# One block of mLSTM, S5, dilated attention, memory attention and experts: where the S5 parameters, the weight pieces and the memory's split are made

### What is the reference?

```python
def reference(x, mem, ...):                                  # x 1024 x 1024, mem 256 x 1024
    proj = rms_norm(x, norm_mix) @ w_in
    m_u, m_o, m_i, m_f, s_u, a_q, a_k, a_v = split(proj)
    y_m = mlstm_mixer(m_u, m_o, m_i, m_f, ...)
    y_s = rms_norm(s5_mixer(s_u, a_re, a_im, log_dt, b, c, ...), s5_out_norm)
    y_a = rms_norm(dilated_attention(a_q, a_k, a_v, rel_bias), attn_out_norm)
    x = x + concatenate([y_m, y_s, y_a]) @ w_out
    x = x + memory_cross_attention(rms_norm(x, norm_xattn), rms_norm(mem, norm_mem), w_q, w_kv, w_o)
    x = x + hier_moe(rms_norm(x, norm_ffn), ...)             # 32 experts, top 2
    return rms_norm(x, final_norm)

def s5_mixer(u, ...):                                        # parameters, independent of u
    dt = exp(log_dt); mag = exp(a_re * dt)
    ab = mag * (cos(a_im * dt), sin(a_im * dt))              # complex
    b_bar = (ab - 1) / a * b
    # state[t] = ab * state[t-1] + b_bar @ u[t];  y = Re(c @ state) + d * u
    z = gelu(y); return z * sigmoid(z @ w_glu + b_glu)

def memory_cross_attention(xn, memn, w_q, w_kv, w_o):
    q = xn @ w_q
    k, v = split(memn @ w_kv)
    return softmax(q k^T / 16) v @ w_o
```

### What does the change do?

Three things. The S5 parameter chain becomes a generator that VectorE runs in steps inside the input projection, one step behind group 9 and one behind each group from 17 on; ScalarE's four activations of it stand ahead of groups 8, 10 and 12; the results lie in a part of yT that is free between these stages. In the s5 stage the chain is gone. The memory norm writes high and low at once, and the first two chunks of the key weights are loaded at the end of the output projection. All pieces of the memory projections are 128 columns wide, rounded by ScalarE and subtracted by VectorE; the values are made with the weight stationary (so they come out turned) and are turned back by 16 transposes between the first query groups.

```diff
+def s5_parameters(k, dve, sem, bc):
+    GP = S5_G // 2
+    BT, WL, pw, pr, bb = k.s5.BT, k.s5.WL, k.s5.powers, k.s5.down, k.s5.b_bar
+    t1 = k.yT[:, 0:2, :]
...
+    dve.wait_ge(sem["act"], 1)
+    tt(p_("mag"), a_re, p_("dt"), ALU.mult)
...
+    yield
+    dve.wait_ge(sem["act"], 4)
+    dve.wait_ge(sem["free"], 4)
...
+    tt(u_w, b_re, down[0], ALU.mult, ready=False)
+    yield
+    tt(v_w, b_im, down[1], ALU.mult)
+    tt(BT[:, 0], u_w, v_w, ALU.subtract)
+    yield
...
 def in_projection(k):
...
+                sp.dma_start(bc[:, :, :, :], k.w["s5_bc"]).then_inc(s5_sem["b_in"], 16)
                 for t in range(TT):
...
                 norm.scalar(act)
                 for g in range(0, len(groups), 2):
+                    if g == 8:
+                        log_dt = VECS["log_dt"][0]
+                        act.wait_ge(const_in, 32)
+                        act.activation(k.s5.scalar["dt"], k.vec[:, log_dt:log_dt + 8], ACT.Exp).then_inc(s5_sem["act"], 1)
...
                         dve.tensor_scalar(groups[g][3], psum_of(g), groups[g][4], None, ALU.mult).then_inc(out_dve, 1)
+                    if g == 9 or g > 16:
+                        next(parameters, None)
+                assert next(parameters, "done") == "done"
...
 def s5(k):
...
-                tt(p_("mag"), a_re, p_("dt"), ALU.mult)
-                tt(p_("theta"), a_im, p_("dt"), ALU.mult)
...
-                cmul(BT[:, 0], BT[:, 1], broadcast(bb[:, 0], 2, 8), broadcast(bb[:, 1], 2, 8), down[0], down[1], u_w, v_w)
-                dve.tensor_copy(p_("x"), p_("u")).then_inc(sem["bt"], 1)
...
-                pe.wait_ge(sem["bt"], 1)
                 for r in range(2):
...
-                pe.wait_ge(sem["bt"], 2)
                 pe.wait_ge(sem["ut"], 4)
...
 def output_projection(k, name, chunks, gain_row, first):
...
-                            lambda t, h: memT[:, 4 * h:4 * h + 4, t * P:(t + 1) * P], tb, ring,
+                            lambda t, h: k.memory[0][:, 4 * h:4 * h + 4, t * P:(t + 1) * P], tb, k.x[:, 2:5, :],
...
+                            low=lambda t, h: k.memory[1][:, 4 * h:4 * h + 4, t * P:(t + 1) * P])
...
-                        if t == 5:
-                            sp.wait_ge(mem_norm.scaled, MT)
+                        if t == 2:
+                            sp.wait_ge(mem_norm.turned, 2 * MT)
                         sp.dma_start(k.x[:, t, :], k.w["x"][t * P:(t + 1) * P, :]).then_inc(x_in[t], 16)
+                    sp.wait_ge(w_low, 2 * KT)
+                    for i in XA_ORDER[0:2]:
+                        load_chunk(k, sp, i)
...
 def memory_projections(k):
...
-        for h in range(4):
-            part = w.add(15 + h, 256, 0, 256)
-            for t in range(MT):
-                w.group(columns(memory, t * P, (t + 1) * P), columns(part, 0, 256), 256,
-                        k.xv[:, t, h * 256:(h + 1) * 256], 1.0)
+        for m in range(KT):
+            piece(15 + m // 2, m)
+            groups.append((len(pieces) - 1, memory, 0, MEM, values[:, m, :], 1.0))
...
             def _(act):
-                for n in range(2):
-                    part = slice(4 * n, 4 * n + 4)
-                    act.activation(memory[0][:, part, :].bitcast(F32R), memT[:, part, :], ACT.Copy).then_inc(m_high, 1)
+                def round_piece(n):
+                    act.wait_ge(k.chunk_in[pieces[n][0]], 16)
+                    if n >= 2:
+                        act.wait_ge(product, starts[n - 1])
+                    act.activation(ring[0][:, n % 2].bitcast(F32R), pieces[n][1], ACT.Copy).then_inc(rounded, 1)
...
             def _(dve):
+                def split_piece(n):
+                    dve.wait_ge(rounded, n + 1)
+                    dve.tensor_tensor(ring[1][:, n % 2].bitcast(F32R), pieces[n][1], ring[0][:, n % 2], ALU.subtract)\
+                        .then_inc(split, 1)
...
             def _(pe):
-                pe.wait_ge(m_low, 2)
...
+                    if q_first <= g < q_first + KT // 2:
+                        turn(g - q_first)
```

More of the change, by code:

```diff
@@ L58 @@
 WIDE = 264
+XA_SLOTS = 3
 XA_ORDER = tuple(range(11, 19)) + tuple(range(7, 11))
@@ L273, in columns, with __init__, take @@
     return lambda c: [part[:, c, a:b:step] for part in pair]
+class S5Space:
+    def __init__(self, k):
+        gp = S5_G // 2
+        flat = k.yT[:, 2:7, :].rearrange("p a b -> p (a b)")
+        at = [0]
+        def take(n):
+            at[0] += n
+            return flat[:, at[0] - n:at[0]]
+        self.BT = take(2 * gp * S5_L * S5_C).rearrange("p (r g s h) -> p r g s h", r=2, g=gp, s=S5_L)
+        self.WL = take(2 * gp * 9 * S5_C).rearrange("p (r g l h) -> p r g l h", r=2, g=gp, l=9)
+        self.powers = take(2 * 9 * gp).rearrange("p (r l g) -> p r l g", r=2, l=9)
+        self.down = take(2 * 8 * gp).rearrange("p (r l g) -> p r l g", r=2, l=8)
+        self.b_bar = take(2 * gp * S5_C).rearrange("p (r g h) -> p r g h", r=2, g=gp)
+        names = "dt mag theta turns r s_half s_full cos re im xr den inv c_re c_im u v x w_re w_im decay".split()
+        scalars = take(24 * gp).rearrange("p (n g) -> p n g", g=gp)
+        self.scalar = {n: scalars[:, i, :] for i, n in enumerate(names)}
@@ new lines, in s5_parameters, with p_, step, tt @@
+def s5_parameters(k, dve, sem, bc):
+    GP = S5_G // 2
+    BT, WL, pw, pr, bb = k.s5.BT, k.s5.WL, k.s5.powers, k.s5.down, k.s5.b_bar
+    t1 = k.yT[:, 0:2, :]
+    a0 = VECS["a_re"][0]
+    a_re, a_im = k.vec[:, a0:a0 + 8], k.vec[:, a0 + 8:a0 + 16]
+    count = [0]
+    def p_(n):
+        return k.s5.scalar[n]
+    def step(ins, ready=True):
+        count[0] += 1
+        ins.then_inc(sem["chain"], 1)
+        if ready:
+            dve.wait_ge(sem["chain"], count[0])
+    def tt(out, x, y, op, ready=True):
+        step(dve.tensor_tensor(out, x, y, op), ready)
+    def ts(out, x, a, op, b=None, op2=None, ready=True):
+        step(dve.tensor_scalar(out, x, a, b, op, op2) if op2 else dve.tensor_scalar(out, x, a, None, op), ready)
+    dve.wait_ge(sem["act"], 1)
+    tt(p_("mag"), a_re, p_("dt"), ALU.mult)
+    tt(p_("theta"), a_im, p_("dt"), ALU.mult)
+    rounder = float(1.5 * 2.0 ** 23)
+    ts(p_("turns"), p_("theta"), float(np.float32(0.5 / np.pi)), ALU.mult)
+    ts(p_("turns"), p_("turns"), rounder, ALU.add)
+    ts(p_("turns"), p_("turns"), rounder, ALU.subtract)
+    at = p_("theta")
+    for part in (6.28125, 0.0019350051879882812, 3.0199159819336793e-07):
+        step(dve.scalar_tensor_tensor(out=p_("r"), in0=p_("turns"), scalar=-part, in1=at, op0=ALU.mult, op1=ALU.add))
+        at = p_("r")
+    ts(p_("r"), p_("r"), 3.1415925, ALU.min, -3.1415925, ALU.max)
+    ts(p_("u"), p_("r"), 1.0, ALU.mult)
+    yield
+    dve.wait_ge(sem["act"], 4)
+    dve.wait_ge(sem["free"], 4)
+    tt(p_("cos"), p_("s_half"), p_("s_half"), ALU.mult)
+    ts(p_("cos"), p_("cos"), -2.0, ALU.mult, 1.0, ALU.add)
+    tt(p_("re"), p_("mag"), p_("cos"), ALU.mult, ready=False)
+    tt(p_("im"), p_("mag"), p_("s_full"), ALU.mult)
+    yield
+    ts(p_("xr"), p_("re"), -1.0, ALU.add, ready=False)
+    tt(p_("u"), a_re, a_re, ALU.mult, ready=False)
+    tt(p_("v"), a_im, a_im, ALU.mult)
+    tt(p_("den"), p_("u"), p_("v"), ALU.add)
+    step(dve.reciprocal(p_("inv"), p_("den")), ready=False)
+    tt(p_("u"), p_("xr"), a_re, ALU.mult, ready=False)
+    tt(p_("v"), p_("im"), a_im, ALU.mult)
+    tt(p_("u"), p_("u"), p_("v"), ALU.add)
+    tt(p_("c_re"), p_("u"), p_("inv"), ALU.mult)
+    yield
+    tt(p_("u"), p_("im"), a_re, ALU.mult, ready=False)
+    tt(p_("v"), p_("xr"), a_im, ALU.mult)
+    tt(p_("u"), p_("u"), p_("v"), ALU.subtract)
+    tt(p_("c_im"), p_("u"), p_("inv"), ALU.mult)
+    def cmul(o_re, o_im, x_re, x_im, y_re, y_im, u, v):
+        tt(u, x_re, y_re, ALU.mult, ready=False)
+        tt(v, x_im, y_im, ALU.mult)
+        tt(o_re, u, v, ALU.subtract)
+        tt(u, x_re, y_im, ALU.mult, ready=False)
+        tt(v, x_im, y_re, ALU.mult)
+        tt(o_im, u, v, ALU.add)
+    u_s = t1[:, 0, 0:8 * GP].rearrange("p (l g) -> p l g", g=GP)
+    v_s = t1[:, 1, 0:8 * GP].rearrange("p (l g) -> p l g", g=GP)
+    def powers(dst, re, im):
+        step(dve.memset(dst[:, 0, 0, :], 1.0), ready=False)
+        step(dve.memset(dst[:, 1, 0, :], 0.0), ready=False)
+        ts(dst[:, 0, 1, :], re, 1.0, ALU.mult, ready=False)
+        ts(dst[:, 1, 1, :], im, 1.0, ALU.mult)
+        for n in (1, 2, 4):
+            cmul(dst[:, 0, n + 1:2 * n + 1, :], dst[:, 1, n + 1:2 * n + 1, :],
+                 dst[:, 0, 1:n + 1, :], dst[:, 1, 1:n + 1, :], broadcast(dst[:, 0, n, :], 1, n),
+                 broadcast(dst[:, 1, n, :], 1, n), u_s[:, 0:n, :], v_s[:, 0:n, :])
+            yield
+    yield
+    yield from powers(pw, p_("re"), p_("im"))
+    for l in range(8):
+        ts(pr[:, :, l, :], pw[:, :, 7 - l, :], 1.0, ALU.mult, ready=False)
+    yield
+    dve.wait_ge(sem["b_in"], 16)
+    u_b = t1[:, 0, 0:GP * S5_C].rearrange("p (g h) -> p g h", g=GP)
+    v_b = t1[:, 1, 0:GP * S5_C].rearrange("p (g h) -> p g h", g=GP)
```

(215 more changed lines are left out.)

70 lines of the change are left out of this document (8 added, 62 removed).

### Where does the old version spend its time?

The page is one execution under the profiler, slowest core; times in us unless marked ns, Lnnn a source line. Parts: engine busy times, 40 slices in busy tenths (PEclk is TensorE's granted clock), DMA queues, the critical chain, the costliest instruction groups (busy, mean ns, idle before and its releaser), DMA issues. The chain is left out here.

```text
span 1856.5 us, 22863 instructions
## 1 busy us (share of the span) xinstructions
PE 1511.6 (81%) x8546; PEld 1235.8 (67%) x8546; DVE 1104.5 (59%) x1722; ACT 774.7 (42%) x1218; POOL 165.0 (9%) x117
## 2 busy tenths in 40 slices
PE   4989984346599759976999997399999999999970
PEld 3888863335477528766879784278878787777850
DVE  4212232675676674354226531688888888888856
ACT  4000012201577533220014421177777777777742
POOL 0000000000000220000000000001212121212103
PEclk7999986756799869987999998599999999999995
DMA  5112003110410021052015013199999999999947
GB/s 172 46 66 72 0 11 90 63 13 1 148 47 4 4 78 59 1 181 91 1 40 233 35 46 120 46 384 398 398 398 399 397 399 397 399 397 400 397 164 283
DMA packets 137952, 319.15 MB, mean 172 GB/s; under 512 B 10601, under 2 KB 28793, under 8 KB 137473
## 3 DMA queue, kind: packets, MB, share of 16 engines
q1 hardware_dynamic: 130432, 290.81, 42.2%
q0 software_dynamic: 7440, 27.27, 3.9%
HBM read 281.62 MB, written 35.85 MB: 171 GB/s over the span
## 5 line engine op out<-in xcount | busy, mean ns | idle before, releaser
L2302 DVE TENSOR_TENSOR gate_low<-raw_gate,gate_high 128x2048 fp32r<-128x2048 f32 x64 | 143.8, 2288 | 39.0 <-ACT gate_high L2261 39.0
L2302 DVE TENSOR_TENSOR down_low<-yT,down_high 128x2048 fp32r<-128x2048 f32 x64 | 143.8, 2288 | 32.8 <-ACT down_high L2261 32.8
L2261 ACT ACTIVATE down_high<-yT 128x2048 fp32r<-128x2048 f32 x64 | 119.1, 1909 | 83.3 <-DMA yT<-in_expert_w_down 83.3
L2261 ACT ACTIVATE gate_high<-raw_gate 128x2048 fp32r<-128x2048 f32 x64 | 119.0, 1908 | 72.4 <-DMA raw_gate<-in_expert_w_gu 41.6
L2302 DVE TENSOR_TENSOR up_low<-raw_up,up_high 128x2048 fp32r<-128x2048 f32 x64 | 143.4, 2282 | 1.2 <-ACT up_high L2261 1.1
L2261 ACT ACTIVATE up_high<-raw_up 128x2048 fp32r<-128x2048 f32 x64 | 119.0, 1908 | 22.1 <-DMA raw_up<-in_expert_w_gu 22.1
L95 PE MATMUL gate_bank<-gate_high,block_high 128*128 128x512 f32 x256 | 104.2, 407 | 14.4 <-DVE block_low L2308 14.4
L95 PE MATMUL down_bank<-down_high,hidden_high 128*128 128x512 f32 x256 | 103.2, 403 | 8.4 <-DVE down_low L2302 8.4
L95 PE MATMUL up_bank<-up_high,block_high 128*128 128x512 f32 x256 | 102.9, 402 | 0.0
L97 PE MATMUL gate_bank<-gate_high,block_low 128*128 128x512 f32 x256 | 101.4, 396 | 0.0
L96 PE MATMUL gate_bank<-gate_low,block_high 128*128 128x512 f32 x256 | 101.2, 395 | 0.0
(11 more groups left out here) (457 smaller groups left out, 3612.7 us busy)
## 6 DMA issues: line engine op xcount, KB each, us to landing
raw_gate<-in_expert_w_gu SPq DMA_DIRECT2D x32, 2048.0 KB, 11.8
raw_up<-in_expert_w_gu SPq DMA_DIRECT2D x32, 2048.0 KB
yT<-in_expert_w_down SPq DMA_DIRECT2D x32, 2048.0 KB, 11.8
y_dram<-yT SPq DMA_DIRECT2D x32, 512.0 KB, 11.3
xa_chunks<-in_xattn_w_kv SPq DMA_DIRECT2D x8, 1024.0 KB, 5.5
y_dram<-y_zero SPq DMA_DIRECT2D x1, 8192.0 KB, 33.4
mix_chunks<-in_w_in SPq DMA_DIRECT2D x3, 2048.0 KB, 7.8
mixers_ring<-v_dram SPq DMA_DIRECT2D x3, 2048.0 KB, 9.7
```

The costliest lines, as they stand in the source:

```text
L2261: act.activation(half_of(k.parts[part][0], half).bitcast(F32R), half_of(k.raw[part], half), ACT.Copy)\
L2302: dve.tensor_tensor(half_of(k.parts[part][1], half).bitcast(F32R), half_of(k.raw[part], half), half_of(k.parts[part][0], half), ALU.subtra ...
```

### How fast was the old version?

| | before |
|---|---|
| time, median of 3 runs (lowest, highest) | 1856.19 us (1852.3, 1857.74) |
| profiled execution, its own time | 1858.27 us |
| its span | 1856.5 us |
| mean granted TensorE clock | 0.891 |
| TensorE matmul busy | 1511.6 us (81%) |
| VectorE busy | 1104.5 us (59%) |
| ScalarE busy | 774.7 us (42%) |

### What was predicted before the run?

It took VectorE to set the pace in the S5 stage, with TensorE waiting there and in the memory projections. Terms: 1856 - 29 (S5) - 27 (memory) + 1 (load) = 1801 us; predicted 1802 us, between 1788 and 1818.

### Did it help?

The kernel now needs 3.3% less time.

| | before | after |
|---|---|---|
| time, median (lowest, highest) | 1855.22 us, 4 runs (1852.3, 1857.74) | 1794.64 us, 4 runs (1792.83, 1798.42) |
| ratio, 95% interval | | 0.9669 (0.9651 to 0.9688) |
| span of the profiled execution | 1856.5 us | 1793.9 us |
| mean granted TensorE clock | 0.891 | 0.914 |

What follows compares the result with a forecast made beforehand.

Steps and rivals of the forecast that it cites:

- The S5 waits of 17.9 and 6.4 us: S5 stage: TensorE's waits for BT and WL vanish once both are made in the input projection, 24.3 us saved.
- The 64 matmuls that make Km: S5 stage: Km falls from 12.96 to about 10 us if the clock stays up for half of it.
- The turns of BT: S5 stage: the transposes of BT, run right behind the first turns, fall from 3.68 to about 1.9 us.
- The vector work: Input projection: the moved chain's steps are short beside its groups and VectorE is mostly idle there; no cost counted.
- The forecast's way to a slower kernel: Chain steps hold back the projection, narrow pieces starve TensorE: 24 us more, no memory saving, 1862 us; slower given 0.02.
- Loading the S5 matrices ahead of x: Start of the kernel: the earlier load of s5_bc ahead of the x tiles costs 1 us.
- The memory stage would start 6 us sooner: Memory projections: early split and two chunks already there cut the 10.2 us starting wait to some 4 us.
- Eight value groups: Memory projections: narrow, double-buffered pieces bring the value groups from 47 to 23 us, 24 us saved.
- Two microseconds of small stalls: Value groups: ScalarE's rounding and VectorE's subtraction just fit into 2.85 us a group, costing 2 us in stalls.
- The wait before the queries: Memory projections: about 2 us saved of TensorE's 3.3 us wait before the queries.
- Sixteen turns: Memory projections: the 16 added transposes cost 2 us.
- Two more evacuations in the memory norm: Memory norm: two additional evacuations cost 1 us.

Runs made afterwards that it cites:

- S5 part alone: The changed kernel with its memory projections and memory norm put back as before, S5 parameters still made inside the input projection: 1825.24 us, ratio 0.982.
- memory part alone: The changed kernel with the S5 parameter chain back in the s5 stage and output weights loaded in the mLSTM stage: 1828.01 us, ratio 0.9834.

### Why was the prediction right, and which of its terms were off?

The prediction was 1802 us (1788 to 1818); the measured time was 1794.64 us, against 1855.22 us before. Its direction, its range and its two causes held; it was 54 us below the time before (its terms add up to 55 us), where 60.6 us were measured.

The main cause of the result: TensorE no longer sits idle in front of VectorE's preparation in two stages, and it no longer does the work behind those idle times at its lower clock. In the traces about 48 us of waiting are gone (24.3 us in the S5 stage, 23.5 us in the memory projections), and the work behind the waits takes about 14 us less, with the granted clock at 1.00. Each stage gives half: with the S5 part alone the kernel took 31.9 us less than before, with the memory part alone 29.2 us less.

- The S5 waits of 17.9 and 6.4 us for the matrices BT and WL would vanish, 24.3 us: right. With their making moved into the input projection, neither of the two waits is left in the trace, and the stage's 30.8 us are these 24.3 us and the next point's.
- The 64 matmuls that make Km, the S5 kernel within a chunk of 8 steps, would cost about 10 instead of 12.96 us, "if the clock stays up for half of it": this is the term that was mis-sized most. They took 6.74 us, at granted clock 1.00 from first to last, and the 32 turns ahead of them had kept TensorE busy for over 5 us without a wait. The cause was tested: with the waits left in place but filled with matmuls whose results are thrown away, Km took the same 6.74 us. The saving is 6.2 us instead of the 3 us forecast.
- The turns of BT would fall from 3.68 to 1.9 us: not so. They took 3.05 us and the turns of s_in, the S5 input, just before rose from 1.94 to 2.51 us, in the sum 0.1 us saved. Both kernels start the stage at granted clock 1.00, behind a wait of 3.2 to 3.4 us. In the trace after, the clock fell to 0.50 about 1.2 us into the turns of s_in and came back just before Km, so most of the turns ran at the lower level. In the trace before, the 1.94 us of s_in's turns were over before it fell.
- The vector work would cost nothing in the input projection: right. VectorE was busy 25.1 us more between 60 and 257 us, TensorE 186.4 us as before, and the last high x high product started at 258.0 instead of 258.3 us. The forecast's way to a slower kernel, in which the steps of this work hold the projection back, did not come about; it was put at 1862 us, but its own terms (24 us more there, 29 us less in S5, 1 us for a load) give 1852 us.
- Loading the S5 matrices ahead of x would cost 1 us: no such cost shows. The first turn of x started at 13.4 instead of 13.3 us, and between traces of kernels that load them alike or not at all it lies from 12.9 to 13.5 us.
- The memory stage would start 6 us sooner, with the memory split in its norm and two chunks there: right, the wait fell from 10.2 to 3.9 us.
- Eight value groups would take 23 instead of 47 us: right, from the end of the last key product to the end of the last value product they took 23.3 us (46.8 us before). 14.9 us of the saving are the four waits, and about 8.2 us the clock: with the waits left in place but filled with thrown-away matmuls, the stretch was 8.2 us shorter. With the wide pieces put back the changed kernel took 1824.13 us, 29 us more, with waits of 4.4 us and a clock down to 0.61 between them; that is more than the narrow pieces save against the kernel before, since TensorE waited 4.4 instead of 3.7 us for each wide piece there.
- Two microseconds of small stalls: too much. With ScalarE rounding and VectorE subtracting, a group took 2.91 us against the 2.86 us of a group before the change, 0.4 us over eight groups. The wait before the queries was to lose 2 us: it fell from 3.3 to 1.0 us.
- Sixteen turns would cost 2 us: the first query groups did get about 2 us longer by them (12.1 us for each of the first two pairs against 11.25 us later), but in the kernel before the first pair had run partly at the lower clock (12.9 against 11.2 us), so the queries took only 0.4 us longer in all.
- Two more evacuations in the memory norm would cost 1 us: this stays open. The output projection got 1.7 us longer (103.1 against 101.4 us from its first product to its last turn), but with the S5 part alone, whose memory norm is as before, it was 1.6 us longer too.
- Not forecast at all, and smaller: the mLSTM stage is about 2 us shorter in the three kernels that no longer load the output weights beside it (100.6, 101.1, 102.0 us from the projection's last high x high product to the first S5 turn, against 103.1, 103.6, 104.0 us in the others), and attention with the start of the join 1.5 us longer in the same three (159.7 to 160.1 against 158.0 to 158.5 us). The traces put the second down to the round trip of the attention's row ends through DRAM: reading them back was issued 3.2 to 3.6 us after the writing in these three, 1.5 us in the others; why that got slower, and whether the first is the load or where the states now lie, was not tried.

Each of the four waits of 3.7 us before the change brought the clock down anew: the first group behind it took 4.5 to 5.5 us, against 3.1 us in the changed kernel. The Trainium skill, "TensorE: Matmul & The Clock Gate", in the section "HAM oscillation — how this bites in real kernels", describes the same shape: a loop whose every tile waits for its operand starts every tile at the lower clock anew. This case's traces agree: the granted clock over the value groups was 0.78 with waits of 3.7 us and 1.00 without them, or with them filled.

### What carries over to other kernels?

A wait of the engine that sets the pace costs twice here: the wait itself, and the work behind it at the lower clock. In the S5 stage 24.3 us of waiting cost 6.2 us more, over the value pieces 14.9 us cost 8.2 us more; count both when a wait is to be removed. A chain that needs none of the stage's data belongs into the slack of an earlier stage, in steps that each end before that stage next needs the engine. Pieces half as wide, in a ring of two, can be worth more than wide pieces even where they cost transposes, if one group of products covers the making of the next piece.

### What did the runs show of the hardware?

Matmuls whose results are thrown away made the kernel before 15.0 us faster (1842.13 against 1857.16 us), with none of its waits for VectorE's results removed: 64 matmuls of Km went from 12.96 to 6.74 us. In that kernel an idle time of 3.7 us lost it again: the 16 turns behind it took 3.67 us, while 130 turns of the same shape had just run in 14.36 us, 0.11 us each. The rows of that trace, in the idle time and in the turns behind it, show the clock at 1.00 and at 0.50 (the third figure from the end is the granted clock):

```profile
375.50:378.50 3.00, 0.00 (x0) 0.00 (x0) 2.97 (x3) 0.00 (x0) 0.00 (x0) 1.00 0.00 0
379.20:382.60 3.40, 3.40 (x16) 3.40 (x17) 3.37 (x3) 1.75 (x3) 0.00 (x0) 0.50 0.01 2
```

Over the value groups waits of 3.7 us left a mean clock of 0.78, with wide pieces back in the changed kernel waits of 4.4 us also left 0.78, in a longer stretch, with single stretches between them down to 0.61. An idle time ahead does not tell the whole: behind 3.2 us of it the 16 turns of s_in ran at 1.00 from first to last (1.94 us) in the kernel before, behind 3.4 us the clock fell to 0.50 in their middle (2.51 us) in the changed kernel.
